# Half of the convolution branch's SiLU and its gating, moved between two stages of an encoder block

## The edit

The eight SiLU parts keep their `zn` in the attention stage, now all at intervals of 13 pairs. Of `zt` and `zy`, only parts 0 to 3 stay there; parts 4 to 7 are done in the last stage, between the first chunks of its first half. Their tanh goes to a second tile in the memory of the attention values. The first half of the last stage no longer works chunk by chunk: `gates_apart` runs `ga` and `wao` for all eight chunks and both groups, holds the gated attention outputs (`part`) in the memory of the attention keys, and then runs `gb` and `wco` for all chunks. The weight tile `wab` of 256 KB is loaded there as two halves, `wa` and `wc`. The second half of the last stage is computed as before.

```diff
--- before.py
+++ after.py
@@ -358,7 +358,11 @@
         if last and kind in ("ga", "gb", "wo", "g", "u"):
             t.ends("lw", fills[(kind, h, c)], t.full(label))
         if last and kind == "wco":
-            t.ends("lw", fills[("wab", h, c)], t.full(label))
+            t.ends("lw", fills[("wab" if h else "wc", h, c)], t.full(label))
+        if last and kind == "wao" and h == 0:
+            t.ends("lw", fills[("wa", h, c)], t.full(label))
+        if kind == "wao" and h == 0:
+            t.ends("p", fills[("ga", "t")], t.free(label))
         if last and kind == "d":
             for i in range(3):
                 t.ends("lw", fills[("d", h, c, i)], t.up("wdm") if i < 2 else t.full(label))
@@ -367,7 +371,8 @@
         if kind == "wco":
             event = t.up("mt")
             t.mt[label] = event
-            t.ends("p", fills[("ga", "t")], event)
+            if h:
+                t.ends("p", fills[("ga", "t")], event)
             t.ends("p", fills[("gb", "t")], event)
         if kind == "g":
             fills["t"] = late_tile(label)
@@ -377,14 +382,33 @@
     def late_tile(label):
         n = t.ring("p", label, NTP)
         if n < NTP:
-            freed = ("zsl", 8) if n < 2 else ("ao", NH * NG) if n == 2 else t.free(("qh", NG - 1, NH - 1))
+            freed = ("zsl", 4) if n < 2 else ("ao", NH * NG) if n == 2 else t.free(("qh", NG - 1, NH - 1))
             t.tile[("p", label)] = (n, freed)
         return n
 
+    def gates_apart(a, b):
+
+        for c in range(8):
+            late(("ga", a, c), [("ga", 0, c), ("wa", 0, c)])
+            late(("wao", a, c))
+            if c < 4:
+                t.order.append(("zt", 4 + c))
+            late(("ga", b, c))
+            late(("wao", b, c))
+            if c < 4:
+                t.order.append(("zy", 4 + c))
+        for c in range(8):
+            late(("gb", a, c), [("gb", 0, c), ("wc", 0, c)])
+            late(("wco", a, c))
+            late(("gb", b, c))
+            late(("wco", b, c))
+
     def last_stage(h):
 
         a, b = 2 * h, 2 * h + 1
-        for c in range(8):
+        if h == 0:
+            gates_apart(a, b)
+        for c in range(8 if h else 0):
             for g in (a, b):
                 late(("ga", g, c), [("ga", h, c), ("wab", h, c), ("gb", h, c)] if g == a else [])
                 if h and c == 0 and g == a:
@@ -427,8 +451,8 @@
     for i, n in enumerate((84, 100, 116, 132, 148, 168, 200, 232)):
         at.setdefault(n, []).append(("mods", i + 1))
     for j in range(8):
-        for kind, n in (("zn", 3), ("zt", 8), ("zy", 10)):
-            at.setdefault(n + (13 * j if j < 6 else 187 + 15 * (j - 6)), []).append((kind, j))
+        for kind, n in (("zn", 3), ("zt", 8), ("zy", 10))[0:3 if j < 4 else 1]:
+            at.setdefault(n + 13 * j, []).append((kind, j))
     for n in range(64 * NG):
         if n + 2 < 64 * NG:
             t.order.append(("S", (n + 2) // 64, (n + 2) % 64))
@@ -542,7 +566,9 @@
     qans = [qan, None] + [U3[:, at:at + 1024].rearrange("p (k n) -> p k n", k=2) for at in (6144, 7168)]
     tta = sb("tt", [128, NT * GT], F32)
     tt = [tta[:, i * GT:(i + 1) * GT] for i in range(NT)]
-    tz = tta[:, 0:2 * GT].rearrange("p (k n) -> p k n", k=2)
+    KVf = KV.bitcast(F32)
+    part = [KVf[:, i * 4096:(i + 1) * 4096].rearrange("p (c n) -> p c n", c=8) for i in range(2)]
+    tz = [tta[:, 0:2 * GT].rearrange("p (k n) -> p k n", k=2), KVf[:, 8192:9216].rearrange("p (k n) -> p k n", k=2)]
     rec = tt[2]
     tp = list(tt) + [wqt.bitcast(F32)[:, i * GT:(i + 1) * GT] for i in range(2)] + [qat.bitcast(F32)[:, :]]
     sqa = sb("sqa", [128, NSQ * GT], BF16)
@@ -701,6 +727,8 @@
                     load(label, wgt_d[2 * c + (kind == "gb")])
                 elif kind == "wab":
                     load(label, wab_d[c])
+                elif kind in ("wa", "wc"):
+                    load(label, wab_d[c, :, 0:4, :] if kind == "wa" else wab_d[c, :, 4:8, :])
                 elif kind == "wo":
                     load(label, wout_d[c])
                 elif kind in ("g", "u"):
@@ -903,12 +931,15 @@
                 elif kind == "wao":
                     if label[2] == 0:
                         e.wait_ge(s["ao"], 8 * g + 8)
-                    lin(label, weight(("wab", g // 2, label[2])), [aoT[:, g, i, :] for i in range(4)])
+                    lin(label, weight(("wab" if g >= 2 else "wa", g // 2, label[2])), [aoT[:, g, i, :] for i in range(4)])
                 elif kind == "wco":
                     if g == 0 and label[2] == 0:
                         e.wait_ge(s["zsd"], 64 * 16)
-                    w = wr[T.slot[("wab", g // 2, label[2])][0]]
-                    lin(label, w[:, 4:8, :], [zs[:, i, gcol(g)] for i in range(4)])
+                    if g >= 2:
+                        w = wr[T.slot[("wab", 1, label[2])][0]][:, 4:8, :]
+                    else:
+                        w = weight(("wc", 0, label[2]))
+                    lin(label, w, [zs[:, i, gcol(g)] for i in range(4)])
                 elif kind == "wo":
                     if label[2] == 0:
                         need(T.mt[("wco", g, 7)])
@@ -1040,7 +1071,9 @@
                     e.wait_ge(s["zm"], 2 * g + 2)
                     if g:
                         e.wait_ge(s["zsl"], g)
-                    e.activation(out=tz, in_=zc[:, 2 * g:2 * g + 2, :], func=AF.Tanh).then_inc(s["zt"], 1)
+                    if g >= 4:
+                        e.wait_ge(s["pv"], 64 * NG)
+                    e.activation(out=tz[g // 4], in_=zc[:, 2 * g:2 * g + 2, :], func=AF.Tanh).then_inc(s["zt"], 1)
                 elif kind in ("st1", "st2"):
                     rstd(label, rs[g % 2], NORM[label][1])
                 elif kind in ("ga", "gb"):
@@ -1246,7 +1279,7 @@
                                         scalar2=vecs[:, V_BLN + k:V_BLN + k + 1], op0=ALU.mult, op1=ALU.add).then_inc(s["zm"], 1)
                 elif kind == "zy":
                     e.wait_ge(s["zt"], g + 1)
-                    e.scalar_tensor_tensor(out=zsP[:, 2 * g:2 * g + 2, 0:512], in0=tz, scalar=1.0, in1=zc[:, 2 * g:2 * g + 2, :],
+                    e.scalar_tensor_tensor(out=zsP[:, 2 * g:2 * g + 2, 0:512], in0=tz[g // 4], scalar=1.0, in1=zc[:, 2 * g:2 * g + 2, :],
                                            op0=ALU.add, op1=ALU.mult).then_inc(s["zsl"], 1)
                 elif kind == "mods":
                     mods(g, 12 + 4 * g, 16 + 4 * g)
@@ -1275,13 +1308,14 @@
                     need(T.full(label))
                     need(T.free(first))
                     i = T.tile[("p", first)][0]
-                    e.scalar_tensor_tensor(out=tp[i], in0=tp[i], scalar=1.0, in1=bank(T.bank[label][0]), op0=ALU.add,
-                                           op1=ALU.mult).then_inc(done(label), 1)
+                    apart = part[g % 2][:, label[2], :]
+                    e.scalar_tensor_tensor(out=apart if kind == "wao" and g < 2 else tp[i], in0=tp[i], scalar=1.0, in1=bank(T.bank[label][0]),
+                                           op0=ALU.add, op1=ALU.mult).then_inc(done(label), 1)
                     if kind == "wco":
                         need(T.free(("wao",) + label[1:]))
                         need(T.free(label))
-                        ia = T.tile[("p", ("ga",) + label[1:])][0]
-                        e.tensor_tensor(out=m2T[:, label[2], hcol(g)], in0=tp[i], in1=tp[ia], op=ALU.add).then_inc(s["mt"], 1)
+                        mixed = apart if g < 2 else tp[T.tile[("p", ("ga",) + label[1:])][0]]
+                        e.tensor_tensor(out=m2T[:, label[2], hcol(g)], in0=tp[i], in1=mixed, op=ALU.add).then_inc(s["mt"], 1)
                 elif kind in ("wo", "d"):
                     c = label[2]
                     need(T.full(label))
```

## The computation

```python
q_a, kv_a, k_rope, conv_in, gate_logits = jnp.split(h @ w_in[l], IN_SPLITS, axis=-1)
...
y_a = mla_attention(q_nope, q_rope, k_nope, k_rope, v) @ w_attn_o[l]

u, u_gate = jnp.split(conv_in, 2, axis=-1)
z = u * jax.nn.sigmoid(u_gate)
z = depthwise_conv(z, w_dw[l], b_dw[l])
z = jax.nn.silu(layer_norm(z, g_conv_ln[l], b_conv_ln[l]))
y_b = z @ w_conv_out[l]

g_a, g_b = jnp.split(gate_logits, N_BRANCH, axis=-1)
merged = jax.nn.sigmoid(g_a) * y_a + jax.nn.sigmoid(g_b) * y_b
x = x + gate_m * (merged @ w_out[l])
```

## Baseline

| | before |
|---|---|
| time, median of 3 runs | 1231.38 us (1228.91 to 1257.14) |
| the profiled execution's own time | 1232.29 us |
| its span on the slowest core | 1230.9 us |
| TensorE busy | 1113.7 us, 90% |
| VectorE busy | 598.4 us, 49% |
| ScalarE busy | 519.5 us, 42% |
| mean DMA throughput | 82 GB/s |
| chain that ended last: TensorE, VectorE, ScalarE, DMA, issue | 80%, 5%, 5%, 5%, 3% |

### Its profile

One profiled execution on the slowest core, in us unless ns is written; L12 is line 12 of the kernel. 1 busy time (PEld: TensorE's weight loads), 2 busy tenths in 40 slices (PEclk: granted clock), 3 DMA queues, 4 the chain that ended last, 5 costly groups with the idle time before them and its releaser, 6 DMA issues.

```text
span 1230.9 us, 17378 instructions; the slowest of 8 cores (1220.7 to 1230.9 us)
## 1 busy us (share of the span) xinstructions
PE 1113.7 (90%) x5205; PEld 480.8 (39%) x5308; DVE 598.4 (49%) x758; ACT 519.5 (42%) x679; POOL 170.5 (14%) x320
## 2 busy tenths in 40 slices
PE   1379999899999999999979999999999889999994
PEld 0133444333443333444424444444444334444441
DVE  6228774589556765434643334113544643343114
ACT  1266475889999998222421111113122411111111
POOL 4022410000110001211111111111111111111100
PEclk9999999899999999999979999999999989999997
DMA  9992130001333246854435455556973445555414
GB/s 174 179 214 56 28 60 9 9 18 26 59 57 68 35 74 150 129 78 69 69 51 83 73 79 70 71 80 121 214 154 53 69 69 79 77 75 71 71 24 136
DMA packets 68165, 100.98 MB, mean 82 GB/s; under 512 B 20848, under 2 KB 26480, under 8 KB 68080
## 3 DMA queue, kind: packets, MB, share of 16 engines
q0 software_dynamic: 39872, 68.99, 37.9%
q1 hardware_dynamic: 28208, 30.88, 10.0%
HBM read 153.21 MB, written 8.39 MB: 131 GB/s over the span
## 4 chain that ended last, share of the span: by engine, by line
PE 80%; DVE 5%; ACT 5%; DMA 5%; issue 3%; SPq 0%; DVEq 0%; POOL 0%; ACTq 0%; POOLq 0%
PE psb L930 24%; PE psb L739 17%; PE psb L939 12%; PE psb L867 9%; PE psb L885 7%; PE psb L802 4%; DMA KV<-w_ada_c 3%; PE psb L846 3%; DMA U<-x_t 2%; ACT U L1038 2%; DVE xha L1092 2%; DVE U L1299 2%; ACT xha L1038 1%; PE psb L772 1%; PE psb L922 1%
## 5 line engine op out<-in xcount | busy, mean ns | idle before, releaser
L1038 ACT ACTIVATE U<-psb 128x1024 bf16<-128x1024 f32 x171 | 169.5, 1021 | 11.1 <-PE psb L867 10.4
L867 PE MATMUL psb<-U,KV 128*128 128x512 bf16 x500 | 151.0, 382 | 15.7 <-ACT U L1038 9.8
L930 PE MATMUL psb<-U,KV 128*128 128x512 bf16 x658 | 150.7, 385 | 9.2 <-DVE U L1094 8.4
L1270 DVE RECIPROCAL tt<-psb 64x512 f32<-64x512 f32 x32 | 107.4, 3355 | 73.9 <-PE psb L885 73.7
L968 ACT ACTIVATE tt<-psb 128x512 f32<-128x512 f32 x93 | 55.2, 597 | 197.3 <-PE psb L930 118.9
L930 PE MATMUL psb<-U,wr 128*128 128x512 bf16 x503 | 116.0, 386 | 9.2 <-DVE U L1094 8.7
L1291 DVE SCALAR_TENSOR_TENSOR U<-psb,small,U 128x512 f32<-128x512 f32 x64 | 47.1, 749 | 145.9 <-PE psb L939 127.9
L885 PE MATMUL psb<-U,KV 128*128 128x512 bf16 x333 | 101.3, 384 | 0.9 <-ACT U L1038 0.4
L930 PEld LDWEIGHTS psb<-U,KV 128*128 128x128 bf16 x672 | 66.0, 98 | 92.0 <-issue 14.6
L1038 ACT ACTIVATE xha<-psb 128x1024 bf16<-128x1024 f32 x85 | 86.8, 1021 | 4.6 <-PE psb L867 4.1
L968 ACT ACTIVATE wq<-psb 128x512 f32<-128x512 f32 x50 | 29.8, 597 | 119.4 <-PE psb L930 75.1
(11 more groups left out here) (170 smaller groups left out, 1409.4 us busy)
## 6 DMA issues: line engine op xcount, KB each, us to landing
KV<-w_gu_c POOLq DMA_DIRECT2D x42, 256.0 KB, 4.5
U<-x_t SPq DMA_DIRECT2D x32, 256.0 KB, 19.8
wr<-w_ada_c POOLq DMA_DIRECT2D x32, 256.0 KB, 7.1
U<-x_t SPq DMA_DIRECT2D x16, 512.0 KB, 14.0
wr<-w_gu_c POOLq DMA_DIRECT2D x32, 256.0 KB, 4.3
out<-U SPq DMA_DIRECT2D x32, 256.0 KB, 5.5
KV<-w_ada_c POOLq DMA_DIRECT2D x4, 1024.0 KB, 29.6
KV<-w_gate_c POOLq DMA_DIRECT2D x16, 256.0 KB, 7.0
```

Of the source, the lines that this page charges most:

```text
L867: m = e.matmul(bank(2 * (N % 2) + i), kT[:, hd, kt * 128:(kt + 1) * 128], qT[:, hd, :], start=True, stop=True)
L930: m = e.matmul(bank(b), w[:, k, :], m2T[:, k, hcol(g)], start=(k == 0), stop=(k == 7))
L1038: e.activation(out=pT[N % NPT], in_=PSB[N % 2][:, :], func=AF.Exp, scale=ATTN_SCALE).then_inc(s["exp"], 1)
L1270: e.reciprocal(out=rec[o, :], in_=b[dn, lo:lo + 512]).then_inc(s["rc"], 1)
```

## Timing with the edit

About level: a run takes 0.27% less time than it did.

| | before | after |
|---|---|---|
| time, median of 9 runs each, side by side | 1230.46 us | 1226.78 us |
| ratio after to before, 95% interval | | 0.9973 (0.9964 to 0.9982) |
| span of the profiled execution, slowest core | 1230.9 us | 1224.7 us |
| first exp to last exp of the attention stage, core 4 | 270.7 us | 267.1 us |
| last exp to the first norm statistics of the feed-forward block, core 4 | 101.7 us | 101.7 us |

The kernel is about 3.3 us faster (0.27% of 1230.46). The ratio leaves out the runs in the chip's slow state; the medians are over all nine. The two spans differ by 6.2 us, which is more: they are single executions, and the front stage alone put the first exp of core 4 at 218.2 us before and at 216.2 us after. So the stages are measured by themselves. Of the 256 exps, 171 write the tile `U`, the first and the last among them.

What follows compares the result with a forecast made beforehand. The prediction took TensorE and ScalarE, both near their limit in the attention stage, as the bound. Four departing tanhs, two in full and two at three quarters, gave about 3.5 us less, nothing for the last stage: 1228 us, range 1223 to 1235.

Steps and rivals of the forecast that it cites:

- The size of the term: Attention stage: four tanhs of 0.89 to 1.05 us leave ScalarE, for about 3.5 us less in all.
- the discount of half a tanh: Attention stage: two of the four tanhs counted at three quarters, since TensorE may take over as the limit.
- VectorE's four products: Four products of about one microsecond each, moved to the last stage, disappear in idle time; vector products free tiles no later.
- the reordering: Last stage: matmuls stay the same in number and shape, so reordering them saves nothing.
- The last stage's idle time: Last stage, 520 to 590 us: ScalarE busy 17.57 and VectorE 28.81 of 70 us, so moved tanhs and products disappear there.
- The way to the other side: Last stage: TensorE stalls at weights, convolution projection or x loads lose 8 us against 3.5 won, giving 1236 us; no chance given.
- the thin weight lead: Start of last stage: first weight slots free only when attention ends, small transfers compete; TensorE might stall two transfers' time.
- the first convolution projection: Last stage, first reader of the moved transfers: TensorE might stall some microseconds here or at the later x loads.
- the later loads of x: Last stage: alternative place to the first convolution projection for a TensorE stall of some microseconds.
- the 1.9 us seen in the attention stage: Median landing time the prediction assumed for each of the 32 transfers moved to the last stage.
- over 20 us of gates before the first reader: Last stage: attention gates stand over 20 us in front of the convolution projection, first reader of the 32 moved transfers.

## Looking back

### Why the prediction was right

Predicted were 1228 us, within 1223 to 1235 us, as "within 2%"; measured were 1226.78 us and a ratio of 0.9973 (0.9964 to 0.9982). Against the 1231.38 us known at the time, the forecast was 3.4 us less; side by side it is 3.7 us between the medians and 3.3 us by the ratio.

**The main cause.** Four tanhs of 128x1024, 1.05 us each, left ScalarE in the attention stage. There ScalarE's exps and TensorE's matmuls run at nearly the same pace: around the first two of them, from 285 to 315 us, TensorE was busy for 14.07 and 14.36 and ScalarE for 14.46 and 14.73 of each 15 us. Behind each of the four tanhs TensorE waited for an exp to free a score bank, for 0.83, 0.53, 0.84 and 1.05 us. The stage went from 270.7 to 267.1 us on core 4, and TensorE's waits of its score matmuls for exps from 12.9 to 9.5 us. With only those four tanhs put back, their results unused, the stage took 270.5 to 271.0 us over the cores again and the kernel 1229.0 us, equal to the kernel before (ratio 1.0, 0.999 to 1.0009).

**The size of the term.** The prediction took the tanhs at the 0.89 to 1.05 us that they stand for on the chain of waits, counted two in full and two at three quarters, and came to 3.5 us. The stage gave 3.6 us, 0.9 us for each tanh on average. That the two numbers are so close is in part luck: the sum works out at about 1.0 us for a tanh, which was a little too much, and the discount of half a tanh was not needed, since the second pair of tanhs gave 1.8 us and the first pair gave 1.8 us too. Nor is the gain the same at each tanh as it happens: in the first pair the lead grows by 0.86 us at the first tanh, and the total of 1.8 us is only reached early in the third group of queries, in a stretch that holds no tanh.

Each of the four tanhs lasted 1.05 or 1.06 us, and the exp behind it started 0.95 us after the tanh's start, so the two rows overlap by 0.10 us. The Trainium skill, "ScalarE: Activation LUTs", section "What ACT_TABLE_LOAD costs", gives about 93 ns of overlap between such instructions, and this trace agrees. Four times 0.95 us is 3.8 us; what took up the last 0.2 us was not shown.

**What lies off the path.** The prediction gave VectorE's four products no price. With the four products alone put back, their results unused, the kernel took 1225.16 us (ratio 0.997) and the stage 267.2 to 267.5 us on seven cores: right. It also gave the reordering no price. With the new order of gates alone, all eight SiLU parts at their old places, the kernel took 1230.33 us (ratio 1.0006, 0.9995 to 1.0017) and the stretch behind the last exp the same 101.7 us: right. Putting the two moved normalisations back at their late places changed nothing (1225.08 us, ratio 0.997), which the prediction had not discussed.

**The last stage's idle time.** The prediction said that ScalarE and VectorE would take the moved work without TensorE noticing. The stretch from the last exp to the first norm statistics, before and then after (busy us of TensorE, its weight loads, VectorE, ScalarE and GpSimd over the stretch, and then the mean of its two halves):

```profile
sum 101.70, PE 100.77 PEld 45.66 DVE 43.88 ACT 25.66 POOL 17.48; mean PE 50.39 PEld 22.83 DVE 21.94 ACT 12.83 POOL 8.74
```
```profile
sum 101.70, PE 101.30 PEld 45.74 DVE 48.43 ACT 29.45 POOL 21.69; mean PE 50.65 PEld 22.87 DVE 24.22 ACT 14.72 POOL 10.84
```

ScalarE took 3.8 us more and VectorE 4.6 us more in a stretch of unchanged length.

**The way to the other side** was a stall at the thin weight lead, at the first convolution projection, or at the later loads of x. None came, but the margin was smaller than the prediction's terms suggest. It priced a transfer at the 1.9 us seen in the attention stage and counted on over 20 us of gates before the first reader. Those transfers now took 5.5 us at the median, beside the weight loads, and SyncE issued them without a break (start, length, queue, line, count):

```profile
492.29 23.87 SPq L682 DMA_DIRECT2D U<-U  x32
519.24 7.98 SPq L689 DMA_DIRECT2D U<-x_t  x8
```
```profile
528.04 1.03 PE L767 MATMUL psb<-U,KV 128*128 128x512 bf16 x4
```

The last product ended at 507.7 us, 20.3 us before that first convolution projection of 528.04 us. The loads of x, which wait for all the transfers, begin at 519.24 us, so 8.8 us were left of it. Most of the other 11.5 us was SyncE's issuing, which ended at 516.16 us: it took about 6 us for each part, and the parts came every 5.2 us.

### What to carry to other kernels

ScalarE was busy for only 42% of the whole span, and yet the four tanhs of 1.05 us in the attention stage cost 0.9 us each on average, because there two engines keep nearly the same pace; the same tanhs are free in the next stage. Read the price of an operation from the stage it runs in, and from the distance to the start of its engine's next instruction (0.95 us here) rather than from its length. To learn which part of a move pays, put one engine's share of the work back with its result unused: the four tanhs brought all of the time back, the four products none.

### What the runs showed of the hardware that was not expected

The attention stage has a second, shorter length on single cores, with and without the change: 269.7 us on core 5 of the kernel before, where the others have 270.7 to 271.0 us, 265.9 us on core 2 with the four products put back, where the others have 267.2 to 267.5 us, and 266.0 us on cores 2 and 6 with the normalisations put back. These are 4 of the 48 cores in the six traces. The granted clock differs there. Core 0 and then core 2 of the kernel with the products put back, from 240 to 255 us (stretch and length, busy us of TensorE, its weight loads, VectorE, ScalarE and GpSimd, granted clock, DMA share, GB/s):

```profile
240.00:255.00 15.00, 12.88 (x51) 5.00 (x49) 12.87 (x14) 11.72 (x13) 0.00 (x0) 0.89 0.09 18
```
```profile
240.00:255.00 15.00, 12.69 (x57) 5.29 (x57) 14.33 (x14) 12.87 (x14) 0.00 (x0) 1.00 0.10 20
```

Core 0 was granted a mean of 0.89 in this stretch (2.4 GHz is 1.00, the lower level of 1.2 GHz is 0.5), core 2 the full clock throughout. By the normalising reciprocal of the next head, at about 257 us, core 2 had gained 1.56 us on core 0, and the difference then stays the same to the end of the stage. The other three short cores have 1.00 in this stretch too; of the 44 others, 43 have 0.89, and one, which started the stage later, has 0.95. In the stretch before it, from 225 to 240 us, both had the full clock, with TensorE busy for 12.87 and 12.79 of 15 us. Why some cores kept it was not tested. For the comparison it means that a change of 3.6 us has to be read from the many cores that agree, or from cores with the same granted clock.

The transfers of 32 KB took 1.9 us at the median to land in the attention stage and 5.5 us in the last stage, where the DMA engines also carried the weights and were busy for 97% of the time from 483.3 to 534.3 us. How much of the difference is the weights and how much that all 32 were issued in a row was not separated.
